# Moving loads, conversions and softmax sums at the borders of a recurrence in an 8-core layer kernel

**Profiler page.** How to read it: one execution, slowest core, us unless ns; L and a number is a source line. 1 busy time by engine, 2 the same in 40 slices (tenths; PEclk the granted TensorE clock), 3 DMA queues, 4 the chain that set the end, 5 groups by cost and what they waited for, 6 DMA issues and landing times.

```text
span 3883.3 us, 56514 instructions; the slowest of 8 cores (3855.1 to 3883.3 us)
## 1 busy us (share of the span) xinstructions
PE 3442.6 (89%) x15244; PEld 1483.4 (38%) x15244; DVE 2832.5 (73%) x3088; ACT 2309.4 (59%) x3029; POOL 777.8 (20%) x814
## 2 busy tenths in 40 slices
PE   4688888877877867999999999999999999999989
PEld 1333333333323322334444444444444444444434
DVE  0655555648888887788888888788788788788732
ACT  1666666658989886756556556556556555555420
POOL 2333333321010101141130030030030030030020
PEclk7899999999989988999999999999999999999978
DMA  9566666586786665466444344354343354353354
GB/s 216 152 170 180 189 184 186 148 220 174 197 216 203 189 201 109 96 155 156 108 144 128 99 141 126 96 145 123 99 148 120 102 147 121 95 151 104 95 156 125
DMA packets 286404, 574.08 MB, mean 148 GB/s; under 512 B 50864, under 2 KB 141360, under 8 KB 274224
## 3 DMA queue, kind: packets, MB, share of 16 engines
q1 hardware_dynamic: 213872, 402.27, 35.3%
q0 software_dynamic: 36032, 111.57, 13.5%
q10 hardware_dynamic: 36192, 56.64, 4.7%
HBM read 480.02 MB, written 137.63 MB: 159 GB/s over the span
## 4 chain that ended last, share of the span: by engine, by line
PE 67%; DVE 8%; issue 7%; DMA 7%; ACT 6%; POOL 2%; SPq 1%; another core or an unknown queue 1%; ACTq 0%; DVEq 0%; POOLq 0%
PE psq L980 16%; PE psq L935 11%; PE psq L916 11%; PE psq L983 8%; PE psq L819 7%; PE psq L878 3%; PE psq L889 3%; PE psq L967 2%; DVE xco L1250 2%; PE psq L970 2%; PE psq L973 2%; DVE acc L1244 1%; PE psq L835 1%; DMA t<-qg 1%; ACT a2buf L1185 1%
## 5 line engine op out<-in xcount | busy, mean ns | idle before, releaser
L1198 ACT ACTIVATE pt<-psq 128x1024 bf16<-128x1024 f32 x1088 | 1094.5, 1023 | 583.7 <-PE psq L916 471.3
L1244 DVE TENSOR_TENSOR acc<-acc,pt 128x1024 f32<-128x1024 f32 x920 | 1186.9, 1290 | 145.8 <-ACT pt L1198 118.7
L980 PE MATMUL psq<-mt,wr 128*128 128x512 bf16 x2816 | 704.6, 387 | 5.7 <-ACT mt L1226 4.7
L916 PE MATMUL psq<-qh,KT 128*128 128x512 bf16 x2176 | 652.2, 382 | 42.8 <-ACT pt L1198 28.0
L935 PE MATMUL psq<-pt,Vt 128*128 128x512 bf16 x2176 | 651.8, 381 | 13.8 <-DVE raw L1447 13.8
L819 PE MATMUL psq<-hT,wi 128*128 128x512 bf16 (+1 forms) x2016 | 485.3, 398 | 39.9 <-DMA wi<-w_in 31.6
L980 PEld LDWEIGHTS psq<-mt,wr 128*128 128x128 bf16 x2816 | 276.9, 99 | 362.8 <-issue 82.4
L983 PE MATMUL psq<-aT,wr 128*128 128x512 bf16 x1408 | 344.4, 383 | 0.0
L1234 ACT ACTIVATE th<-psq 128x512 f32<-128x512 f32 x176 | 105.1, 597 | 399.2 <-PE psq L980 399.1
L1250 DVE SCALAR_TENSOR_TENSOR xco<-ub,pp,xco 128x512 f32<-128x512 f32 (+3 forms) x270 | 219.0, 812 | 155.5 <-ACT xco L1059 135.6
L916 PEld LDWEIGHTS psq<-qh,KT 128*128 128x128 bf16 x2176 | 209.6, 98 | 308.4 <-issue 73.6
(11 more groups left out here) (138 smaller groups left out, 4099.9 us busy)
## 6 DMA issues: line engine op xcount, KB each, us to landing
wr<-WFI SPq DMA_DIRECT2D x176, 512.0 KB, 4.0
wr<-WFO SPq DMA_DIRECT2D x128, 352.0 KB, 3.5
wf<-WT SPq DMA_DIRECT2D x128, 256.0 KB, 5.9
wm<-w_mod SPq DMA_DIRECT2D x24, 1024.0 KB, 18.1
xc<-XC POOLq DMA_DIRECT2D x10, 2176.0 KB, 11.8
t<-qg SPq DMA_DIRECT2D x320, 64.0 KB, 2.0
wr<-WOL SPq DMA_DIRECT2D x64, 320.0 KB, 3.1
rb<-RD POOLq DMA_DIRECT2D x64, 256.0 KB, 4.7
```

The lines of the kernel that those rows point to most:

```text
L916: mm = tensor.matmul(bank[2 * (i % 2) + half], lhsT=KT[h // 4][:, kc * 128:(kc + 1) * 128], rhs=qh[n % 4][:, :], start=True, stop=True)
L980: mm = tensor.matmul(out, lhsT=w[:, o:o + 128], rhs=mt[part][:, :], start=part == 0, stop=last)
L1198: scalar.activation(out=pt[i % 4][:, :], in_=pair[i % 2][:, :], func=AF.Exp, scale=SCL).then_inc(a_exp, 1)
L1244: return vector.tensor_tensor(out=out, in0=a, in1=b, op=op)
```

**Starting point.**

- time, three runs: 3868.25, 4083.23, 4224.82 us
- profiled execution: its time, its span: 3884.84 us, 3883.3 us
- TensorE, VectorE, ScalarE, GpSimd busy: 89%, 73%, 59%, 20%
- chain that ended last: TensorE, VectorE, DMA, ScalarE: 67%, 8%, 7%, 6%
- 840 to 860 us: TensorE busy, granted clock: 8.74 us, 0.74
- 860 to 880 us: TensorE busy, granted clock: 10.95 us, 0.88
- 1456 to 1478 us: TensorE busy, granted clock: 8.43 us, 0.58
- 1500 to 1526 us: TensorE busy, granted clock: 22.38 us, 0.93
- 2100 to 3883 us: TensorE busy, granted clock: 1742.18 us, 0.98

**Computes.**

```
def hybrid_mixer(...):                                      # one layer, batch 8, 4096 tokens, width 1024
    u, g, q, k, v, ga, gb = split_in(h @ w_in)              # widths 1280, 1280, 1024, 256, 256, 1024, 1024
    xl = dw_conv(u, conv_w, conv_b)                         # context (256 tokens) and latent tokens
    lru_lat, _ = bidirectional_rglru(xl, xcx, ...)          # sigmoid gates, a = exp(log_a), two scans
    ya = (lru_lat * gelu(g)) @ w_out_lru
    attn = block_attention(rope(norm(q)), [k_ctx; rope(norm(k))], v)   # 8 heads, 2 kv heads, 4352 keys
    yb = attn @ w_out_attn
    return (sigmoid(ga) * ya + sigmoid(gb) * yb) @ w_out

h = modulate(rmsnorm(x, norm_mix), sh_m, sc_m)
x = x + g_m * hybrid_mixer(h, ...)
x = x + g_f * swiglu(modulate(rmsnorm(x, norm_ffn), sh_f, sc_f), w_ffn_in, w_ffn_out)
```

**Patch.** The 16 conversions of WT move from the end of each latent tile to places in tiles 1 to 7. The first three WT tiles are read into wf at a place in tile 8, not after its end. The recurrence's first input is asked for two places before the end of tile 8, the second in line 1; the 24 mixer weight conversions are spread over lines 1 to 19, not 0 to 19. The first three Q tiles lie where a gate-weight buffer was (free after line 17), not where line 19 still works, and are read ahead of V. The exponentials' tiles (pt) lie where the merge gates' input was, so ScalarE waits for the merge gates' last sum and not for VectorE's scans. In line 19 ScalarE does all five squares. All 17 steps of the first head are summed by TensorE (5 were), and VectorE hands on zeros as that head's folded sum. The 38 FFN conversions go at steps 24 + 6k, not 6 + 6.5k.

```diff
--- before.py
+++ after.py
@@ -338,6 +338,7 @@
     to = [ar.alloc([128, 512], BF16, "to") for _ in range(4)]
     tib.append(ar.alloc([128, T], F32, "tib"))
     xcb = [ar.alloc([128, T], BF16, "xcb") for _ in range(2)] + xcb23
+    at_hf = ar.mark()
     hf = ar.alloc([128, 8, 512], BF16, "hf")
     abuf.append(ar.alloc([128, T], F32, "abuf"))
     a2buf.append(ar.alloc([128, T], F32, "a2buf"))
@@ -346,6 +347,7 @@
 
 
     ar.reset(max(ar.mark(), front_end))
+    at_gw = ar.mark()
     gw = [ar.alloc([128, 12, 128], BF16, "gw") for _ in range(2)]
     NWF = 4
     wf = [ar.alloc([128, 1024], BF16, "wf") for _ in range(NWF)]
@@ -354,8 +356,6 @@
 
     ar.reset(persist)
 
-    qh = [ar.alloc([128, 512], BF16, "qh") for _ in range(4)]
-    pt = [ar.alloc([128, 1024], BF16, "pt") for _ in range(4)]
     acc = ar.alloc([128, 1024], F32, "acc")
     ach = ar.alloc([128, 512], F32, "ach")
     hi = [ar.alloc([128, 512], BF16, "hi") for _ in range(2)]
@@ -368,25 +368,35 @@
     rs = ar.alloc([128, 512], F32, "rs")
     rb = [ar.alloc([128, 512], F32, "rb") for _ in range(2)]
     sq = [ar.alloc([128, 512], F32, "sq") for _ in range(2)]
+    tmw = ar.alloc([128, 8, 512], F32, "tmw")
+    qh3 = ar.alloc([128, 512], BF16, "qh")
     assert ar.cur <= persist + 6 * 2 * T
     ar.reset(persist + 6 * 2 * T)
     Vt = ar.alloc([128, 34, 256], BF16, "Vt")
     KT = [ar.alloc([128, T], BF16, "KT") for _ in range(2)]
+    NW = 6
     att = [ar.alloc([128, 512], BF16, "att") for _ in range(8)]
     zt = ar.alloc([128, 10, 512], BF16, "zt")
     tm = [ar.alloc([128, 512], F32, "tm") for _ in range(4)]
     mt = [ar.alloc([128, 512], BF16, "mt") for _ in range(8)]
+    wr = [ar.alloc([128, 2048], BF16, "wr")]
+    assert ar.cur <= at_hf
+    ar.reset(at_hf)
+    pt = [ar.alloc([128, 1024], BF16, "pt") for _ in range(4)]
     x1 = [ar.alloc([128, 512], F32, "x1") for _ in range(8)]
     aT = ar.alloc([128, 22, 512], BF16, "aT")
-    tmw = ar.alloc([128, 8, 512], F32, "tmw")
     th = [ar.alloc([128, 512], F32, "th") for _ in range(3)]
-    NW = 6
-    wr = [ar.alloc([128, 2048], BF16, "wr") for _ in range(NW)]
+    wr += [ar.alloc([128, 2048], BF16, "wr") for _ in range(3)]
+    assert ar.cur <= at_gw
+    ar.reset(at_gw)
+    qh = [ar.alloc([128, 512], BF16, "qh") for _ in range(3)] + [qh3]
+    wr += [ar.alloc([128, 2048], BF16, "wr") for _ in range(2)]
 
 
     units, light = front_units()
     NU = len(units)
     UI = {key: p for p, key in enumerate(units)}
+    WT_AT = sorted(UI[t, "g", i] for t in range(1, 8) for i in ((0, 3, 6) if t < 3 else (1, 5)))
     QK = {key: n for n, key in enumerate([u for u in units if u[1] in "kq"])}
 
     def un(t, m):
@@ -438,16 +448,17 @@
     fill = filler_plan()
 
     ACT_SQ = [(0, 1, 2, 3, 4), (0, 4)]
-    NACT = [sum(len(ACT_SQ[ln % 2]) for ln in range(n)) for n in range(21)]
+    ACT_SQ = [ACT_SQ[0] if ln == 19 else ACT_SQ[ln % 2] for ln in range(20)]
+    NACT = [sum(len(ACT_SQ[ln]) for ln in range(n)) for n in range(21)]
     TI = [0, 1, 1, 0]
-    FFN_CAST = [6 + 13 * k // 2 for k in range(38)]
+    FFN_CAST = [24 + 6 * k for k in range(38)]
     SCL = 1.0 / float(np.sqrt(128.0))
     K0 = 0.7978845608028654
     K1 = 0.044715
 
     def on_pe(i):
 
-        return i < NI and i % 17 > 3 and i % 17 % 3 == 1
+        return i < 17 or i < NI and i % 17 > 3 and i % 17 % 3 == 1
 
     adds = [0]
     for i in range(8 * NI):
@@ -659,7 +670,7 @@
                     sp.wait_ge(v_t1, 80)
                     sp.wait_ge(d_h, 16)
                     load_h(0)
-                if p == NU:
+                if p == UI[8, "g", 4]:
                     sp.wait_ge(d_wt, 256)
                     for f in range(NWF - 1):
                         sync.dma_start(out=wf[f][:, :], in_=WT_d[f, :, :]).then_inc(d_wf[f], 16)
@@ -686,13 +697,11 @@
                     sp.wait_ge(v_sum, 36)
                     load_k(0)
                     sp.wait_ge(pe_g, 180)
+                    for n in range(3):
+                        load_q(n)
                     sync.dma_start(out=Vt[:, :, :], in_=V_d.rearrange("p (c n) -> p c n", n=256)).then_inc(d_v, 16)
                     load_k(1)
                 for c in range(5):
-                    if (ln, c) == (19, 4):
-                        sp.wait_ge(v_scan, 95)
-                        for n in range(3):
-                            load_q(n)
                     for f in fill[ln, c]:
                         load_wf(f + NWF - 1)
                         if f % 16 == 15 and f < 127:
@@ -925,11 +934,12 @@
                 pe.wait_ge(v_raw, n)
                 if on_pe(i):
                     g = YG["den", 0, h]
-                    if pr == 4 and before[g] >= 0:
+                    first = 4 if n else 0
+                    if pr == first and before[g] >= 0:
                         pe.wait_ge(v_y, emptied[before[g]][1])
                     for half in range(2):
                         tensor.matmul(bank[ybank[g]][0:1, :], lhsT=onesb[:, 0:1], rhs=pt[i % 4][:, half * 512:(half + 1) * 512],
-                                      start=pr == 4 and half == 0, stop=False)
+                                      start=pr == first and half == 0, stop=False)
                 for half in range(2):
                     kc = pr * 2 + half
                     mm = tensor.matmul(bank[4], lhsT=Vt[:, kc, (h // 4) * 128:(h // 4 + 1) * 128],
@@ -1175,7 +1185,7 @@
                                       bias=lc[:, 60 + col:61 + col]).then_inc(a_i, 1)
                     for f in kept:
                         store_to(f)
-                    if ci in ACT_SQ[d]:
+                    if ci in ACT_SQ[ln]:
                         square(ln, ci)
                 act.wait_ge(a_a2, NACT[ln + 1])
                 act.wait_ge(v_a2, 5 * (ln + 1) - NACT[ln + 1])
@@ -1187,7 +1197,7 @@
                 merge_tanh(f)
             for f in late:
                 store_to(f)
-            act.wait_ge(v_scan, 95)
+            act.wait_ge(pe_t, 128)
 
 
             def exps(i):
@@ -1401,7 +1411,7 @@
                 for ci in range(5):
                     if ln < 20:
                         gated_input(ln, ci)
-                        if ci not in ACT_SQ[ln % 2]:
+                        if ci not in ACT_SQ[ln]:
                             square(ln, ci)
                     if ln > 0:
                         scan(ln - 1, ci)
@@ -1426,15 +1436,19 @@
                 dve.wait_ge(a_exp, i + 1)
                 first = 2 if on_pe(17 * n + 1) else 1
                 if pr == first:
-                    dve.wait_ge(v_ach, 1 * n)
+                    dve.wait_ge(v_ach, n - 1)
                     tt(acc[:, :], pt[(i - first) % 4][:, :], pt[i % 4][:, :], ALU.add).then_inc(v_acc, 1)
                 else:
                     dve.wait_ge(v_acc, n_acc(i) - 1)
                     tt(acc[:, :], acc[:, :], pt[i % 4][:, :], ALU.add).then_inc(v_acc, 1)
             def fold_sum(n):
+                if n == 0:
+                    vector.memset(hi[0][:, :], 0.0).then_inc(v_hi, 1)
+                    vector.memset(lo[0][:, :], 0.0).then_inc(v_hilo, 1)
+                    return
                 dve.wait_ge(v_acc, n_acc(17 * n + 16))
                 tt(ach[:, :], acc[:, 0:512], acc[:, 512:1024], ALU.add).then_inc(v_ach, 1)
-                dve.wait_ge(v_ach, n + 1)
+                dve.wait_ge(v_ach, n)
                 if n >= 2:
                     dve.wait_ge(pe_y, YG["den", (n - 2) // 8, (n - 2) % 8] + 1)
                 vector.tensor_copy(out=hi[n % 2][:, :], in_=ach[:, :]).then_inc(v_hi, 1)
@@ -1571,6 +1585,11 @@
                     load_gw(0)
                 if p == UI[8, "g", 3]:
                     load_gw(1)
+                if p == UI[8, "g", 9]:
+                    pool.wait_ge(pe_m, 24)
+                    for i in range(4):
+                        pool.wait_ge(d_xco[i], 16 * uses(81, 4, i))
+                    load_xc(0)
                 if unit(p - 3, "kq") and units[p - 3][0] > 0:
                     u = QK[units[p - 3]]
                     pool.wait_ge(v_t1, u - 1)
@@ -1586,8 +1605,9 @@
                     gpsimd.tensor_copy(out=xcbo[u % 4][:, 0:k1 - k0], in_=xco[u % 4][:, 0:k1 - k0]).then_inc(p_xcb, 1)
                 for _, t, kc in behind(p, "x"):
                     x_add(t, kc)
-                for _, _, c in behind(p, "m"):
-                    gpsimd.dma_start(out=WT_d[c - 8, :, :], in_=wt_d[c - 8, :, :]).then_inc(d_wt, 16)
+                if p in WT_AT:
+                    k = WT_AT.index(p)
+                    gpsimd.dma_start(out=WT_d[k, :, :], in_=wt_d[k, :, :]).then_inc(d_wt, 16)
 
 
             def load_gg(m):
@@ -1603,14 +1623,9 @@
                 part = [k < e for e in (8, 16, 24, 46, 62)].index(True)
                 gpsimd.dma_start(out=dst, in_=src).then_inc(d_wc[part], 16)
 
-            pool.wait_ge(pe_m, 24)
-            for i in range(4):
-                pool.wait_ge(d_xco[i], 16 * uses(81, 4, i))
-            load_xc(0)
             end_front(pool)
```

(6 more changed lines are left out.)

**Predicted.** ScalarE and VectorE were taken to bound the recurrence and TensorE what follows, so savings come from idle time at two borders: 15 + 20 = 35 us off 3868 to 3885 us, so 3842 us, range 3812 to 3882 us.

**After the run.** The edit hardly moved the run time (-0.49%).

The changed kernel takes 3848.2 us (median of six runs, 3843.57 to 3852.81). The kernel before, run beside it six times, takes 3863.81 to 3879.28 us in four of them, with a median of 3869.27 us. Executions more than 1.5% above the fastest of their kernel, most of which show a lower granted clock on the cores of one die, are in no ratio: here 4083.23 and 4224.82 us of the kernel before, and over half of the executions in some experiments, whose times are therefore given "at best". The ratio is 0.9951, 95% interval 0.9937 to 0.9965: about 19 us saved (the two medians are 21 us apart). The profiled execution has a span of 3849.2 us on its slowest core, core 3.

What follows compares the result with a forecast made beforehand.

Steps and rivals of the forecast that it cites:

- The first border: Projections to recurrence: TensorE's waits for gate-weight tiles and VectorE's for the recurrence input go, partly hidden: about 15 us saved.
- The second border: Recurrence to attention: the first head needs no VectorE and ends near 1479 instead of 1499: 20 us saved.
- The FFN conversions begin 18 steps later, end at the same step and stay ahead of their readers: nothing.: In attention: FFN weight conversions start later but stay ahead of their readers, so no time is saved or lost.
- The strongest way to a slower time: Projections and attention: moved conversions and tile reads delay stores, inputs and weight tiles by more than the borders give: 3895 us.

Runs made afterwards that it cites:

- The second border's part alone: Kernel before with only Q and pt at new places, first head summed by TensorE, five line-19 squares on ScalarE: 3860.48 and 3866.82 us, no ratio.

**Why the prediction was right in direction and in its range, and what it mis-sized.**

The forecast was 3842 us in 3812 to 3882 us, most likely within 2%; measured were 3848.2 us and a ratio of 0.9951 (0.9937 to 0.9965). It forecast 35 us saved, and 19 us were. Mechanism and place of the gain were right; two terms of its sum were too large, and one that it put at nothing was two effects that cancel.

**Main cause of what was saved: idle time at two borders.** At the border from projections to recurrence the stretch from the last projection to the first square root fell from 37.9 to 24.8 us (median of eight cores), because TensorE's wait for the first gate-weight tiles, 11.3 us, was gone. The border's part alone (earlier conversions of these weights and earlier reads of tiles and input), put into the kernel before, gave the same 24.7 us and a ratio of 0.9974 (0.9961 to 0.9987). At the border to attention the stretch from the last square root to the first head's end fell from 45.8 to 31.2 us, because ScalarE no longer stood 15.8 us until VectorE had ended the recurrence, nor TensorE 14.1 us for Q. The border's part alone gave 15.1 us there. The two borders of the change together gave 27.7 us.

**The first border was forecast at 15 us; 13.1 were measured.** The forecast named 17.8 us of TensorE in two waits for tiles and 11.4 us of VectorE for the recurrence input, and took both waits to go, with part of one hidden. Of TensorE's two only the longer lies ahead of the first square root (11.3 us; ScalarE stood 11.6 us behind it), and the sums right behind it took 3.20 us (granted clock 0.64 from 852 to 856 us), against 1.89 us in the changed kernel (1.00): 12.6 of the 13.1 us. The other, 6.5 us, came behind the first square root, and that it shrank to 3.5 us shows nowhere in the recurrence's time. VectorE's wait stayed at 10.3 us and cost nothing that shows, as the first square root did not wait for VectorE. That 15 came so near is in part luck, then: it counted waits that gave nothing, and left out the clock. Where several engines wait in a stretch, what counts is the wait on which its end depends.

**The second border was forecast at 20 us; 14.6 came at the head's end.** The head summed by TensorE was put at 24 us, from three pairs of matmuls at 0.43 us. On the slowest core it took 29.3 us, from its first exponential (1440.58) to the copy of its values (1469.88). Two terms were too small. First, a step took 1.49 us and not 1.28 us, as TensorE's order there shows (start us, us):

```profile
1452.23 0.59 PE L941 MATMUL psq<-pt,onesb 128*1 128x512 bf16 x2
1452.75 0.61 PE L945 MATMUL psq<-pt,Vt 128*128 128x512 bf16 x2
1453.19 0.59 PE L925 MATMUL psq<-qh,KT 128*128 128x512 bf16 x2
1453.72 0.59 PE L941 MATMUL psq<-pt,onesb 128*1 128x512 bf16 x2
```

From scores (L925) to sums (L941) it is 0.53 us, from sums to values (L945) 0.52 us, from values to scores 0.44 us: the pairs on both sides of a change to or from the one-column weight are 0.09 us longer. Second, the clock is low as the head starts, behind 6.68 us in which TensorE stood. The same core by stretches (us, PE busy, PEld, DVE, ACT, POOL, granted clock, DMA share, GB/s):

```profile
1440.00:1446.00 6.00, 4.25 (x10) 0.74 (x10) 5.79 (x5) 3.92 (x5) 0.00 (x0) 0.50 0.25 53
1446.00:1452.00 6.00, 6.00 (x24) 1.56 (x22) 5.79 (x4) 3.72 (x4) 0.00 (x0) 0.90 0.00 0
1452.00:1470.00 18.00, 18.00 (x74) 4.73 (x72) 9.04 (x9) 12.29 (x12) 0.56 (x1) 1.00 0.22 76
```

A granted clock of 0.50 is 1.2 GHz, the lower level; the first pairs there are 0.94 us apart. Seventeen steps at 1.49 us are 25.3 us, 3.6 us more than at 1.28 us; the rest of the 29.3 us is this start.

**The step that failed: "The FFN conversions begin 18 steps later, end at the same step and stay ahead of their readers: nothing."** They were judged by whether their result is there in time, and it is. What they cost is order in GpSimd's queue, which they share with three small transfers a head, above all the 2 KB of softmax denominators for which VectorE stands. It went both ways:
- Behind the first head, the stretch to step 36 (the recurrence's first output projection) fell from 28.9 to 25.0 us, and VectorE's wait for the first head's denominators from 2.7 to 8.7 us on the eight cores to 0.4 to 4.4 us. With the conversions at the old steps and the rest of the change in place, it took 39.2 us. Three conversions stood in GpSimd's order ahead of the first head's denominators, each waiting for the one before to land, and VectorE stood 22.3 us. The second border's part alone gained 15.1 us and lost 13.1 us right behind. So it is the start at step 24 that carries the 14.6 us past the second head.
- With the new steps later heads lost 8.5 us up to the first merged projection (191.1 to 199.6 us) and 3.3 us behind it (190.7 to 194.0 us). VectorE's wait for the 2 KB of denominators was 23 to 37 us on each core from 1440 to 1790 us, against 11 to 17 us before. With the conversions moved right behind these transfers that wait was 6 to 15 us and the stretch 194.6 us; with them moved so that one mostly stood right ahead, 42 to 53 us and 208.5 us. TensorE stood 19.2 us in the stretch before, 25.1 us after, 22.8 and 34.4 us in those two runs (medians of eight cores). Small transfers issued less than 1 us behind a conversion were 8 of 88 before, 29 of 88 after, none of 90 and 52 of 89 in the two runs. The rest of the 8.5 us and the 3.3 us are not traced further.
- The two nearly cancel: from the last projection to the last FFN output the median core took 3004.7 and 3011.7 us in two profiles with the old steps, 3007.1 us with the new ones. That "nothing" was near the difference between the two is luck; with either, some 8 to 11 us net of what the borders gave were lost behind them, and the sum had no term for that.

The Trainium skill, in "DMA: Bandwidth & Descriptors", section "Queues, rings and completion order", states that each DMA engine takes turns between the queues it has work for, and that each queue has a ring of its own on each engine. That is about turns between queues, which no run here compares. What the traces show is order within one queue: issued behind a conversion the small transfer took 5.08 us, and with one behind it VectorE went on 1.8 us after its issue (1514.34 to 1516.12 us). By that rule the transfer would take turns with the conversion if it were issued on another engine's queue; no run here shows that. Nor is it shown whether the time goes in the DMA engines' queues or in what GpSimd does to make a transfer ready.

**The sum.** 13.1 + 14.6 + 3.9 saved, 1.7 + 8.5 + 3.3 lost, 0.5 saved in the rest: 18.6 us by medians of stretches, 19.8 us by the median core, 19 us by the ratio of the timed runs. The 1.7 us in the recurrence, where mixer conversions are one line later, also stood in the run with the first border alone, but not in the two runs that only moved the FFN conversions (579.3 and 578.9 us), and single cores differ there by over 10 us (573.6 to 584.9 us in the changed kernel), so it is not shown. The strongest way to a slower time had two parts. That loads in the projections delay others does not show: the last projection came at 832.6 us before and 830.8 us after (medians). And the late conversions were to delay weight tiles: from 1430 us to the end TensorE waited for weight tiles 2.3 us at most on any core, and never for one that these conversions make. They delayed transfers of 2 KB.

**What to carry to other kernels.**

When work is moved on a queue that also carries small transfers which an in-order engine waits for, don't ask only whether the moved work ends in time: ask what is issued right behind it. Put a large transfer just behind the small one rather than just ahead of it, and look at where a queue stands when a head or tile starts earlier than it did; a gain at one border can be lost by the next instruction that was tied to the old timing. Check single stretches on all cores, since parts of a change may cancel in the time.

**What the runs showed of the hardware.**

- A 2 KB transfer on GpSimd's queue landed 4.6 to 10.3 us after its issue when a conversion of 512 or 352 KB had been issued less than 1 us ahead of it (29 transfers of the changed kernel, eight cores), and 1.5 to 1.6 us when one of 512 KB was issued less than 1 us behind it and none was under way (15 transfers of the kernel before).
- Pairs of 512-column matmuls next to a pair with a one-column weight were 0.52 to 0.53 us apart at a granted clock of 1.00, against 0.44 us from one full pair to the next.
